# Transposing keys and layer-1 input rows by DMA instead of on TensorE, in a two-layer hybrid decoder trunk

**Trace summary.** How to read it: one execution, slowest core, us unless ns; L and a number is a source line. 1 busy time by engine, 2 the same in 40 slices (tenths; PEclk the granted TensorE clock), 3 DMA queues, 4 the chain that set the end, 5 groups by cost and what they waited for, 6 DMA issues and landing times.

```text
span 3300.3 us, 65803 instructions; the slowest of 8 cores (3283.7 to 3300.3 us)
## 1 busy us (share of the span) xinstructions
PE 3117.7 (94%) x19776; PEld 1633.2 (49%) x19776; DVE 2338.3 (71%) x4336; ACT 1887.6 (57%) x2947; POOL 602.5 (18%) x711
## 2 busy tenths in 40 slices
PE   5777989999999999999999999999999999999997
PEld 2443445455555555455555555455555555555443
DVE  5566677767777777777777777776777777777665
ACT  4654655655556565655656656565565656566523
POOL 5424331111111111211111111121111111111121
PEclk8888999999999999999999999999999999999999
DMA  8979786566646565565655656466565556555552
GB/s 254 272 217 289 257 255 200 179 191 195 190 150 192 179 193 185 190 178 164 201 179 182 199 173 200 146 192 194 184 192 187 164 179 189 188 176 192 169 189 99
DMA packets 291796, 635.57 MB, mean 193 GB/s; under 512 B 27776, under 2 KB 44160, under 8 KB 291456
## 3 DMA queue, kind: packets, MB, share of 16 engines
q1 hardware_dynamic: 274768, 614.59, 57.7%
q0 software_dynamic: 16688, 16.78, 3.7%
HBM read 553.67 MB, written 94.37 MB: 196 GB/s over the span
## 4 chain that ended last, share of the span: by engine, by line
PE 77%; DVE 6%; DMA 5%; issue 5%; ACT 4%; POOL 2%; SPq 1%; DVEq 0%; ACTq 0%; POOLq 0%
PE pbB L410 11%; PE pbA L410 11%; PE pbC L410 10%; PE pbD L410 10%; PE pbA L522 5%; PE pbB L522 5%; PE pbC L522 5%; PE pbD L522 4%; DMA wo<-woutB 2%; PE pbE L503 2%; PE pbF L507 2%; PE pbA L420 2%; PE pbD L420 1%; PE pbC L420 1%; DMA lng<-w_in 1%
## 5 line engine op out<-in xcount | busy, mean ns | idle before, releaser
L1040 POOL TENSOR_TENSOR lnmv<-lnmv,mhalf 128x1 f32<-128x1 f32 x128 | 184.0, 1438 | 1623.5 <-DVE lnmv L947 1623.5
L410 PE MATMUL pbA<-xTb,wp 128*128 128x512 bf16 x1152 | 273.8, 381 | 0.0
L410 PE MATMUL pbB<-xTb,wp 128*128 128x512 bf16 x1152 | 273.7, 381 | 0.0
L410 PE MATMUL pbD<-xTb,wp 128*128 128x512 bf16 x1152 | 272.1, 379 | 0.0
L410 PE MATMUL pbC<-xTb,wp 128*128 128x512 bf16 x1152 | 272.1, 379 | 0.0
L410 PE MATMUL pbA<-xTa,wp 128*128 128x512 bf16 x920 | 227.3, 391 | 25.4 <-DMA xTa<-xt 21.4
L980 DVE TENSOR_TENSOR cat_c<-sg,cv 128x512 bf16<-128x512 f32 x128 | 106.4, 831 | 201.3 <-POOL sg L1058 199.8
L1058 POOL TENSOR_TENSOR sg<-zaf,sg 128x512 f32<-128x512 f32 x128 | 163.9, 1281 | 314.1 <-ACT sg L733 311.3
L956 DVE SCALAR_TENSOR_TENSOR xres<-xres,lnmv,lnb 128x1024 f32<-128x1024 f32 x128 | 166.6, 1301 | 75.9 <-POOL lnmv L1040 75.7
L410 PE MATMUL pbD<-xTa,wp 128*128 128x512 bf16 x880 | 211.3, 384 | 8.8 <-DMA wp<-winB 5.7
L410 PE MATMUL pbC<-xTa,wp 128*128 128x512 bf16 x904 | 215.6, 382 | 0.0
(11 more groups left out here) (212 smaller groups left out, 6619.8 us busy)
## 6 DMA issues: line engine op xcount, KB each, us to landing
wp<-winB SPq DMA_DIRECT2D x1044, 256.0 KB, 3.4
wo<-woutB SPq DMA_DIRECT2D x116, 768.0 KB, 8.3
xres<-x SPq DMA_DIRECT2D x128, 512.0 KB, 5.0
x<-xres SPq DMA_DIRECT2D x64, 512.0 KB, 4.2
y<-xres SPq DMA_DIRECT2D x64, 512.0 KB, 4.1
winB<-wp SPq DMA_DIRECT2D x72, 256.0 KB, 9.8
xTa<-xt POOLq DMA_DIRECT2D x15, 1024.0 KB, 14.8
lnb<-w_in SPq DMA_DIRECT2D x24, 512.0 KB, 9.3
```

The costliest lines, as they stand in the source:

```text
L410: mm = T.matmul(p[:], lhsT=wp[:, kc, :], rhs=xT[:, kc, :], start=(kc == 0), stop=(kc == 7))
L1040: P.tensor_tensor(out=mv[:, 2:3], in0=mv[:, 1:2], in1=k.mhalf[:], op=ALU.pow).then_inc(S["lnrstd"], 1)
```

**Old kernel.**

- device time, median of 3: 3302.35 us
- the profiled execution: 3301.33 us, span 3300.3 us
- cores, spans: 3283.7 to 3300.3 us
- mean granted TensorE clock: 0.982 to 0.984
- TensorE (PE) busy: 3117.7 us, 94%
- VectorE (DVE) busy: 2338.3 us, 71%
- ScalarE (ACT) busy: 1887.6 us, 57%
- GpSimd (POOL) busy: 602.5 us, 18%
- chain of waits that ended last: PE 77%, DVE 6%, DMA 5%, issue 5%, ACT 4%
- DMA, SP's queue: 614.59 MB, 57.7% of the 16 engines' time

**Task.**

```python
for layer in range(DEPTH):                        # 2
    z = x @ w_in[layer]                           # (B,S,4608)
    za, zb, zc, zg, zx = split(z, [1024, 2048, 3072, 4096])
    if layer % 2 == 0:                            # HGRN2, 8 heads of 128
        q = silu(za); f = lb + (1 - lb) * sigmoid(zb); k = 1 - f; v = zc
        S_t = diag(f_t) S_{t-1} + k_t v_t^T;  o_t = S_t^T q_t
        mix = rms_norm(o) * norm_w * silu(zg)
    else:                                         # gated depthwise conv, width 3
        mix = za * conv3(zb * zc) * silu(zg)
    xa = softmax(zx @ mem_k^T * 128**-0.5) @ mem_v   # 4 heads
    y = concat([mix, xa]) @ w_out[layer]          # (B,S,1536) @ (1536,1024)
    x = layer_norm(DN_ALPHA * x + y, ln_g[layer], ln_b[layer])
```

**Modification.** Two kinds of transposes leave TensorE, together with their fills of PSUM bank E and VectorE's copies out of it. SP's queue issues transposing DMAs from SBUF to SBUF instead: one of 128x512 bf16 per unit from `ktb` to `ktok`, and four of 128x1024 bf16 per superblock from `xbb` to `xTb`. Semaphores `ktok` and `xtb` take the place of the bank's. The keys' DMA is issued after the first of a step's other weight loads, the rows' DMAs at the start of SP's steps 8n+7. VectorE's write of the next `ktb` now waits for the keys' DMA, and ScalarE's casts into `xbb` for the rows' DMAs of the superblock before. The memory tokens are still transposed on TensorE.

```diff
@@ -60,7 +60,7 @@
 SEMS = (
     ["full_" + b for b in BANKS] + ["drained_" + b for b in BANKS]
     + ["consts", "mhalf", "ident", "fresh", "zero", "params", "affine", "lng0", "lng1", "lbl", "lbp", "convw", "normw", "lbsig"]
-    + ["mem_in", "mstat", "mvar", "mrstd", "mneg", "mnorm", "mscale", "mtb"]
+    + ["mem_in", "mstat", "mvar", "mrstd", "mneg", "mnorm", "mscale", "mtb", "ktok", "xtb"]
     + [f"stage{i}" for i in range(8)] + ["recast", "bounce", "wo_back0", "wo_back1"] + [f"x_first{c}" for c in range(4)]
     + [f"{n}{i}" for n in ("part", "back") for i in range(NPARTS)] + [f"wo_load{i}" for i in range(4)]
     + [f"{n}{i}" for n in ("x_res", "stored") for i in range(NRES)] + ["x_in0", "x_in1"]
@@ -448,14 +448,8 @@
         mm.then_inc(full, 1)
 
     def unit_scores(u):
-        p, full = open_bank("E", "kt", u)
+        p, full = open_bank("F", "sc", u)
         pe.wait_ge(S["ktb"], u + 1)
-        pb = p[:].bitcast(BF16)
-        for c in range(4):
-            cs = slice(c * 128, (c + 1) * 128)
-            mm = T.transpose(out=pb[:, cs], in_=k.ktb[:, cs], identity=k.ident[:])
-        mm.then_inc(full, 1)
-        p, full = open_bank("F", "sc", u)
         pe.wait_ge(S["qtb"], u + 1)
         for c in range(4):
             cs = slice(c * 128, (c + 1) * 128)
@@ -464,7 +458,7 @@
 
     def unit_state(u):
         p, full = open_bank("G", "ds", u)
-        pe.wait_ge(*k.drained("kt", u))
+        pe.wait_ge(S["ktok"], 16 * (u + 1))
         pe.wait_ge(*k.drained("v", u))
         for c in range(4):
             cs = slice(c * 128, (c + 1) * 128)
@@ -522,44 +516,26 @@
             mm = T.matmul(p[:], lhsT=rows[:, tt * 128:(tt + 1) * 128], rhs=k.wo[:, half, kc, :], start=(kc == 0), stop=(kc == 11))
         mm.then_inc(full, 1)
 
-    def transposes(sb, tt):
-
-        p, full = open_bank("E", "yt", sb, tt)
-        pe.wait_ge(S["xbb"], 4 * sb + tt + 1)
-        pb = p[:].bitcast(BF16).rearrange("p (k t) -> p k t", k=8)
-        for kc in range(8):
-            mm = T.transpose(out=pb[:, kc, :], in_=k.xbb[tt][:, kc * 128:(kc + 1) * 128], identity=k.ident[:])
-        mm.then_inc(full, 1)
-
     for s in range(k.nsteps):
         it, j = divmod(s, 8)
         u, v = s, s - 14
         unit, ends, conv = k.has_unit(u), k.has_unit(u - 1), k.has_unit(v)
-        fresh = j == 6 and 0 <= it - 1 < k.nsb
         read, tile = k.memory_read(s), k.out_tile(s)
         xT = k.xTa[it % 2]
         if unit and it > 0:
             pe.wait_ge(S[f"x_in{it % 2}"], 16 * ((it + 1) // 2))
-        if fresh:
-            transposes(it - 1, 0)
         if unit:
             project((0, u, 1), xT)
-        if fresh:
-            transposes(it - 1, 1)
         if unit:
             project((0, u, 0), xT)
         if ends:
             unit_scores(u - 1)
         if unit:
             project((0, u, 3), xT)
-        if fresh:
-            transposes(it - 1, 2)
         if ends:
             unit_state(u - 1)
         if unit:
             project_rows((0, u, 2), xT)
-        if fresh:
-            transposes(it - 1, 3)
         if s == 0:
             memory_transposes(0, 0)
         rows = k.memory_rows(s, 2 if s < 8 else 3)
@@ -578,7 +554,7 @@
             unit_out(u - 1)
         if conv:
             if v % 8 == 0:
-                pe.wait_ge(*k.drained("yt", v // 8, 3))
+                pe.wait_ge(S["xtb"], 64 * (v // 8 + 1))
             project((1, v, 0), k.xTb)
         if read:
             read_values(*read)
@@ -711,7 +687,7 @@
 
     def row_cast(l, sb, tt):
         if sb >= 1:
-            act.wait_ge(*k.full("yt", sb - 1, tt))
+            act.wait_ge(S["xtb"], 64 * sb)
         n = k.tile_no[l, sb, tt]
         act.wait_ge(S["lnout"], n + 1)
         A.copy(out=k.xbb[tt][:], in_=k.xres[n % NRES][:]).then_inc(S["xbb"], 1)
@@ -838,21 +814,9 @@
     def closes(u):
         return u // 8 % k.nsub == k.nsub - 1
 
-    def feature_major(sb, tt):
-        if sb >= 1:
-
-            dve.wait_ge(*k.full("zs", 8 * sb - 1))
-            dve.wait_ge(*k.full("xq", 1, sb - 1, 3))
-        dve.wait_ge(*k.full("yt", sb, tt))
-        pb = k.psum("yt", sb, tt)[:].bitcast(BF16).rearrange("p (k t) -> p k t", k=8)
-        V.tensor_copy(k.xTb[:, :, tt * 128:(tt + 1) * 128], pb).then_inc(k.drain("yt", sb, tt), 1)
-
     def unit_scores(u):
         if u >= 1:
-            dve.wait_ge(*k.full("ds", u - 1))
             dve.wait_ge(*k.full("o", u - 1))
-        dve.wait_ge(*k.full("kt", u))
-        V.tensor_copy(k.ktok[:], k.psum("kt", u)[:].bitcast(BF16)[:, 0:ST]).then_inc(k.drain("kt", u), 1)
         dve.wait_ge(*k.full("sc", u))
         dve.wait_ge(S["ident"], 1)
         V.tensor_tensor(out=k.Ab[:].rearrange("p (c t) -> p c t", c=4), in0=k.psum("sc", u)[:].rearrange("p (c t) -> p c t", c=4),
@@ -901,6 +865,7 @@
         h = u % 8
         if u >= 1:
             dve.wait_ge(*k.full("sc", u - 1))
+            dve.wait_ge(S["ktok"], 16 * u)
         dve.wait_ge(S["en"], u + 1)
         V.scalar_tensor_tensor(out=k.ktb[:], in0=k.thf[:], scalar=-1.0, in1=k.En[:], op0=ALU.add, op1=ALU.mult).then_inc(S["ktb"], 1)
         if u >= 2:
@@ -983,22 +948,13 @@
         it, j = divmod(s, 8)
         u, v = s, s - 14
         read, tile = k.memory_read(s), k.out_tile(s)
-        fresh = j == 6 and 0 <= it - 1 < k.nsb
-        if fresh:
-            feature_major(it - 1, 0)
         if k.has_unit(v - 1):
             conv_taps(v - 1)
             conv_out(v - 1)
-        if fresh:
-            feature_major(it - 1, 1)
         if k.has_unit(u - 1):
             unit_scores(u - 1)
-        if fresh:
-            feature_major(it - 1, 2)
         if k.has_unit(u - 1):
             unit_state(u - 1)
-        if fresh:
-            feature_major(it - 1, 3)
         if k.has_unit(u):
             unit_scan(u)
         if k.memory_rows(s, 1):
@@ -1223,6 +1179,23 @@
             sp.wait_ge(S["recast"], k.stage_last[7] + 1)
         Y.dma_start(out=k.mt[:], in_=k.mem_d[n * 128:(n + 1) * 128, :]).then_inc(S["mem_in"], 16)
 
+    def transpose_keys(u):
+
+        sp.wait_ge(S["ktb"], u + 1)
+        if u >= 1:
+            sp.wait_ge(*k.full("ds", u - 1))
+        Y.dma_start_transpose(out=k.ktok[:].rearrange("p (c f) -> p c f", c=4), in_=k.ktb[:]).then_inc(S["ktok"], 16)
+
+    def transpose_rows(sb):
+
+        if sb >= 1:
+
+            sp.wait_ge(*k.full("zs", 8 * sb - 1))
+            sp.wait_ge(*k.full("xq", 1, sb - 1, 3))
+        for tt in range(4):
+            sp.wait_ge(S["xbb"], 4 * sb + tt + 1)
+            Y.dma_start_transpose(out=k.xTb[:, :, tt * 128:(tt + 1) * 128], in_=k.xbb[tt][:]).then_inc(S["xtb"], 16)
+
     def load_norm(l):
         Y.dma_start(out=k.lng[l][:], in_=k.lng_d[l:l + 1, :].partition_broadcast(128)).then_inc(S[f"lng{l}"], 16)
         Y.dma_start(out=k.lnb[l][:], in_=k.lnb_d[l:l + 1, :].partition_broadcast(128)).then_inc(S[f"lng{l}"], 16)
@@ -1242,6 +1215,8 @@
     for s in range(k.nsteps + 2):
         tile = k.out_tile(s)
         reload = tile and tile[2] == 0 and k.wo_fresh[tile[0], tile[1]]
+        if s % 8 == 7 and 0 <= s // 8 - 1 < k.nsb:
+            transpose_rows(s // 8 - 1)
         for part in k.unit_parts(s):
             if not k.is_cast(part):
                 load_part(part)
@@ -1256,6 +1231,12 @@
         if k.memory_rows(s):
             load_memory(*k.memory_rows(s))
         loads = [part for part in k.other_parts(s) if not k.is_cast(part)]
+        if k.memory_read(s):
+            for part in loads[:1]:
+                load_part(part)
+            loads = loads[1:]
+        if k.has_unit(s - 1):
+            transpose_keys(s - 1)
         for part in loads[:-1]:
             load_part(part)
         if reload:
```

**Forecast.** TensorE was taken to bound the kernel where the change acts. Its 72 us saved, less 10 for late rows and 12 for the start, gave 50 us less: 3252 us, range 3222 to 3370.

**After the run.** The edit cost 1.5% of the run time.

With the change the kernel takes 3342.59 us (median of four runs, 3342.18 to 3380.6) against 3303.26 us for the kernel before: ratio 1.0148, 95% interval 1.0077 to 1.0219. It is slower, by about 39 us. The ratio is one of means, which the execution of 3380.6 us pulls up; the medians give 1.0119.

The account below looks back on a forecast made before the run.

Parts of the forecast that it names:

- What TensorE gives up: TensorE's stream: row transposes 29 us, key transposes 29 us, waits for VectorE's copy 10 to 19 us; 68 to 77 us less.
- VectorE's copies off the path: VectorE's copies that go with the change: said to be off the path, with no gain counted for them.
- The rows: Rows' transposing DMAs, 16 us available: 0 to 4 us late per superblock, up to 60 us in all, 10 in the sum.
- The queue: SP's queue ahead of the rows' transposes, behind both halves of the output weights: estimated at 8 us.
- The price: Transfer time of the rows' four transposing DMAs of 256 KB: 4 times 2 to 3 us.
- The keys: Each unit's 128 KB key transfer: 12 us or more to land, so early even at three times a load's 3.4 us.
- SP would wait for keys before it stages weights: First steps, where DMA is busiest: SP's wait for keys ahead of staging loses 10 to 15 us, 12 in the sum.
- The way that the prediction named as the strongest to the other side: Row transfers of 6 us or more, rows 16 us late in 16 superblocks: about 3500 us; slower overall had 0.29.

**Why the prediction was wrong.**

The forecast was 50 us less. The measured kernel is 39 us slower, because TensorE came to wait for transposing DMAs at two places, each time with the DMA on SP's in-order queue behind other work. The four row transposes of a superblock cost about 5 us each time, which used up nearly all that the removed TensorE work gave; the keys of the first 24 units cost 40 us more on top (47.7 us behind at unit 24, and 7.1 with these keys back on TensorE), and that is the net loss.

**What TensorE gives up was right in kind, and too low.** The prediction took 68 to 77 us off: 0.22 us for each unit's keys, 0.45 us for each set of rows, and the 1.18 us wait for VectorE's copy. In the later superblocks a unit without row transposes became 0.17 to 0.52 us shorter, and the step with them 2.49 us shorter by its scores. Counted the same way, with the 0.9 us of the two sets that lay after them, a superblock gained 5.7 us, 92 us if all 16 did. Part of the difference is a term that the prediction put at nothing: it called VectorE's copies off the path, but TensorE had waited 18.2 us in ten waits for the copy of the keys between 620 and 3100 us.

**The rows: the most mis-sized term.** The prediction had them 0 to 4 us late per superblock, 10 us in all at the likeliest and 60 at most, from 8 us of queue and 2 to 3 us for each transfer. In one such step of the kernel after, the four transposes were issued from 1913.6 to 1927.8 us, landed by 1930.1, and the first projection on them waited 3.08 us. With the weights' own delay, that stretch from one unit's scores to the next lost 5.1 us a superblock: it grew by 3.95 us where it should have shrunk by 1.12. That is 61 us over twelve superblocks, after growing by 14.0 and 8.1 us in the two before them. Both terms were too small. The queue: the DMA engines were already full (share 1.02 to 1.06) until 1682 us in the same step of the kernel before, 15 us into it. A busy share of 57.7% over the span hides this, and the prediction used landing times from the page, medians over the run, instead of the share in the step itself. The price: SP's queue carried 33.6 MB more and its packets took 278 us more of all 16 engines (65.3% of 3341.9 us less 57.7% of 3300.3 us), 121 GB/s, against 323 GB/s for what was there before. The 278 us include what other packets took longer: the 131072 packets of 256 bytes alone, which hold all 33.6 MB, took 217 us of the 16 engines, 155 GB/s. By these two rates a superblock's 1 MB of rows is an estimated 6.8 to 8.7 us of all engines. With the reloads of 1.5 MB ahead of them taken out, the wait for xTb went from 39.2 to 7.1 us between 620 and 3100 us, the four transposes left SP in 7.24 us instead of 14.19, and the kernel took 3277 us, 65 less; the same cut shortened the kernel before by only 4 us. So neither part is enough alone: four transposes with no reload ahead of them arrive in time, and four behind 1.5 MB don't. Whether the place in the queue or the full engines count for more there, the cut does not separate.

On that price the Trainium skill, page "DMA: Bandwidth & Descriptors", section "Latency and other measured facts", gives a measured 261 GB/s for a transposing DMA with a non-contiguous middle dimension. The trace does not agree: 121 and 155 GB/s, the two rates worked out here, are 46% and 59% of it, and the trace decides for this shape, SBUF to SBUF in packets of 256 bytes. The Trainium skill's page "VectorE: DVE Perf Modes", section "The three transpose paths", gives 1309 ns for a DMA transpose of 128x128 bf16. A lone block of that size is in no trace here, and the four blocks of a unit's keys landed in 2.4 us at best and 3.4 us at the median once the start was over.

**The keys: right later, wrong in the start, and this is why the kernel is slower and not merely no faster.** The prediction said that keys would arrive early, having 12 us for one transfer. From unit 24 on that holds: the DMA left SP 0.14 us (median) after the keys were written, and TensorE has no wait for them between 620 and 3100 us, though 22 of the 104 left 6 to 20 us late. For the first 24 units the prediction saw only that SP would wait for keys before it stages weights, and priced that at 10 to 15 us. The wait that counted ran the other way. SP issues in order, and ahead of the keys' DMA stand write-backs that wait for GpSimd's casts, which wait for the staging loads. The DMA left on average 5.7 us, and up to 17.4 us, after its keys were ready, and TensorE stood 57.4 us in nine waits for the turned keys, all in units whose DMA left 3.6 us late or more. By unit 24 the kernel was 47.7 us behind. With the first 24 units' keys back on TensorE it took 3303.92 us, the time of the kernel before. With that kernel carrying idle transposes in the same place, from unit 5 on, it took 3300.05 us, and with SP waiting for the keys as well 3306.2 us. At unit 24 these three were 7.1, 10.6 and 12.3 us behind. So of the 47.7 us some 35 are TensorE's dependence on a transfer at the tail of a blocked queue. The traffic, and SP's wait for the keys (the one term that the prediction had priced, at 10 to 15 us), come to 5 us together; this is hardly more than what two profiles of the same program differ by (3.1 us at unit 16), so they are small, and their sizes are not known. The 7 us that are left without any early key transfer go with the rows: that kernel loses 12.5 us from unit 21 to 22, and TensorE on its slowest core waited 12.4 us for rows there.

**The sum, by stretch (means over the cores):** 47.7 us lost up to unit 24, 4.4 us won from there to unit 127, 7 us in the last steps, 36 us in all; the slowest core, which is the metric, shows 39. Against the forecast the rows are the larger miss (10 us named, 61 us in twelve superblocks alone), the start the second (12 us named, 48 measured); a saving larger than forecast hid part of both. The way that the prediction named as the strongest to the other side (a transfer of 6 us or more, so that rows come 16 us late everywhere) is not what happened: a row transpose landed 5.1 us after its issue at the median, and TensorE waited 3.0 us for rows in a superblock on average, 4.8 at most, between 620 and 3100 us.

What stays open: how much of the 3.5 us that SP spends on a row transpose behind the reload is SP's own work and how much is back-pressure from the full DMA engines. The shortest took 1.25 us, so most of it is not fixed work, but no run held one without traffic. Whether the keys' DMA at an earlier place in SP's queue would save the start was not tried, nor was the kernel that the numbers point to: rows on TensorE, and keys by DMA from unit 24 on. With 0.28 us saved for each of 104 units my estimate for it is about 3274 us (3303 less 29).

**What to carry to other kernels.**

Work moved from a busy engine to an in-order DMA queue inherits all the waits ahead of it there: list, for each stage of the run, what stands in the queue before it and what that waits for, above all in the start, where queues carry staging and write-backs. Judge a transfer with a deadline by the DMA share in the window where it must run, not by the mean of the span. Transposing DMAs belong where the engines are idle; here the gap from 1682 to 1688 us was too late for them.

**What the runs showed of the hardware that I had not expected.**

- A DMA transpose from SBUF to SBUF went in packets of 256 bytes here: the count under 512 B rose from 27776 to 164992, 131072 of them of 256 bytes. They used the 16 engines at 155 GB/s, 2.1 times the engine time for each byte of the other traffic (323 GB/s); with all that the change added to the queue's packets it is 121 GB/s, 2.7 times.
- It held the issuing queue far longer than a load: 1.20 us at the median for 128x512 bf16 and 1.25 us at least for 128x1024, where the issue of a 256 KB load took 0.32 us at the median. Four of them behind 1.5 MB of loads held SP's queue for 12.5 to 14.2 us, and without those loads for 6.4 to 7.7 us.
- With the new idle time in the start the granted clock was lower: from 300 to 400 us TensorE was busy for 69.37 us at a granted clock of 0.86, where the kernel before had 88.18 us at 0.98 (means of stretches at its two levels, 1.2 and 2.4 GHz). Over the whole run cores 4 to 7 had 0.968 to 0.973 against 0.982 to 0.984. Up to unit 24, as a mean over these four cores, TensorE idled for 158.8 us against 117.4 before. Its busy time, each stretch weighted by what was missing of the full clock, lost 42.6 us against 31.1, and it had 11.8 us less to do at full clock. So the 41.2 us by which these cores are late are 41.4 us of idle time and 11.5 us of clock, less the work that went.
